# Expert weights in twenty places of 1 MB, with twelve transfers for an expert in place of six

## The diff under test

The ring keeps its size and its order but is cut into twenty places of 1 MB (256 rows of a matrix, two rows of 4 KB in each partition), and an expert's weights come in twelve transfers. TensorE waits for, and frees, each of the twelve parts by itself. The columns of the activations that belong to a part are picked with a stride of 2 in place of 4, to fit the new order of the rows. The additional arrival semaphores take over ten that the first stage used for other weights, so that their counts start at 32 (`before_parts`).

```diff
-PARTS = 10
+PARTS = 20
+PER_EXPERT = 12
...
-    n = 6 * e + k
+    n = PER_EXPERT * e + k
     return n % PARTS, n // PARTS + 1
...
-    a = 4 * PLACE[q]
-    return m.ring[:, a:a + 4, :]
+    a = 4 * PLACE[q // 2] + 2 * (q % 2)
+    return m.ring[:, a:a + 2, :]
...
 def load_ahead(sp, m, t, e, parts):
-    for k in parts:
-        q, _ = expert_part(e, k)
-        sp.dma_start(part_rows(m, q), expert_rows(t, e, k)).then_inc(m.part_in[q], 16)
+    for pair in parts:
+        for k in (2 * pair, 2 * pair + 1):
+            q, _ = expert_part(e, k)
+            sp.dma_start(part_rows(m, q), expert_rows(t, e, k)).then_inc(m.part_in[q], 16)
...
-    m.part_in = [m.lasting(f"part_in{q}") for q in range(PARTS)]
+    m.part_in = [m.lasting(f"part_in{q}") for q in range(PARTS - C - 2)] + moda_in + [modb_in[0], modb_in[4]]
+    m.before_parts = [0] * (PARTS - C - 2) + [32] * (C + 2)
...
-    w = t[("w_gate", "w_up", "w_down")[k // 2]]
-    k %= 2
+    w = t[("w_gate", "w_up", "w_down")[k // 4]]
+    k %= 4
...
-    return w[0, bass.ds(e, 1), k * 512:(k + 1) * 512, :].rearrange("e (p a) n -> p (e a) n", p=P)
+    return w[0, bass.ds(e, 1), k * 256:(k + 1) * 256, :].rearrange("e (p a) n -> p (e a) n", p=P)
...
-                if k < 5:
-                    sp.wait_ge(w_free, last * 5 + (k + 1))
+                if k < PER_EXPERT - 1:
+                    sp.wait_ge(w_free, last * (PER_EXPERT - 1) + (k + 1))
...
-                    if k < 4:
-                        used(k + 2, before)
+                    if k < 8:
+                        used(k + 4, before)
                     else:
-                        used(k - 4, after)
+                        used(k - 8, after)
...
+            def chunk(b):
+                return slice(b // 2 * 256 + b % 2, b // 2 * 256 + 256, 2)
...
-                    mm = pe.transpose(ps[:, TURN, b * P:(b + 1) * P], xrow[:, b:512:4], ident)
+                    mm = pe.transpose(ps[:, TURN, b * P:(b + 1) * P], xrow[:, chunk(b)], ident)
...
                 for c in range(C):
-                    if c % 4 == 0:
-                        arrived(v, turn, 2 * part + c // 4)
+                    if c % 2 == 0:
+                        arrived(v, turn, 4 * part + c // 2)
...
-                    if c % 4 == 3:
+                    if c % 2 == 1:
                         mm.then_inc(w_free, 1)
```

More of the change, by code:

```diff
@@ L313, in stage_first @@
                            "router_in"))
-    moda_in = [m.sem(f"moda_in{c}") for c in range(C)]
+    moda_in = [m.lasting(f"moda_part_in{c}") for c in range(C)]
     win_in = [m.sem(f"win_in{k}") for k in range(4)]
-    modb_in = {a: m.sem(f"modb_in{a}") for a in (0, 4, 8, 16)}
+    modb_in = {a: m.lasting(f"modb_part_in{a}") for a in (0, 4)} | {a: m.sem(f"modb_in{a}") for a in (8, 16)}
     m.toeplitz_out, m.brows_in = m.lasting("toeplitz_out"), m.lasting("brows_in")
-    m.part_in = [m.lasting(f"part_in{q}") for q in range(PARTS)]
+    m.part_in = [m.lasting(f"part_in{q}") for q in range(PARTS - C - 2)] + moda_in + [modb_in[0], modb_in[4]]
+    m.before_parts = [0] * (PARTS - C - 2) + [32] * (C + 2)
     rows_t, cols_ready, ssum, stds, rstds, normed, x_ps, silu_ready, silu_zero, mods_ps, mods_sb, moda_ps = (
@@ L1311, in expert_rows @@
 def expert_rows(t, e, k):
-    w = t[("w_gate", "w_up", "w_down")[k // 2]]
-    k %= 2
+    w = t[("w_gate", "w_up", "w_down")[k // 4]]
+    k %= 4
     if isinstance(e, int):
-        return w[0, e, k * 512:(k + 1) * 512, :].rearrange("(p a) n -> p a n", p=P)
-    return w[0, bass.ds(e, 1), k * 512:(k + 1) * 512, :].rearrange("e (p a) n -> p (e a) n", p=P)
+        return w[0, e, k * 256:(k + 1) * 256, :].rearrange("(p a) n -> p a n", p=P)
+    return w[0, bass.ds(e, 1), k * 256:(k + 1) * 256, :].rearrange("e (p a) n -> p (e a) n", p=P)
 def stage_experts(nc, m, t):
@@ L1370, in used, with load @@
             def used(k, last):
-                if k < 5:
-                    sp.wait_ge(w_free, last * 5 + (k + 1))
+                if k < PER_EXPERT - 1:
+                    sp.wait_ge(w_free, last * (PER_EXPERT - 1) + (k + 1))
                 else:
                     sp.wait_ge(down_ps, last + 1)
-            def load(e, v, before, after, parts=range(6)):
+            def load(e, v, before, after, parts=range(PER_EXPERT)):
                 for k in parts:
                     q, _ = expert_part(v, k)
-                    if k < 4:
-                        used(k + 2, before)
+                    if k < 8:
+                        used(k + 4, before)
                     else:
-                        used(k - 4, after)
+                        used(k - 8, after)
                     sp.dma_start(part_rows(m, q), expert_rows(t, e, k)).then_inc(m.part_in[q], 16)
@@ L1388, in load_one @@
                 load(e, e % TURN_EXPERTS, last_before(sp, e - 1), last_before(sp, e))
-            load(1, 1, None, last_before(sp, 1), (4, 5))
+            load(1, 1, None, last_before(sp, 1), range(8, PER_EXPERT))
             for e in range(2, TURN_EXPERTS):
@@ L1441, in arrived @@
                 q, times = expert_part(v, k)
-                pe.wait_ge(m.part_in[q], turn * (16 * 6 * TURN_EXPERTS // PARTS) + 16 * times)
+                pe.wait_ge(m.part_in[q], m.before_parts[q] + turn * (16 * PER_EXPERT * TURN_EXPERTS // PARTS) + 16 * times)
             def weights(v, n):
-                q, _ = expert_part(v, n // 4)
-                return part_rows(m, q)[:, n % 4, :]
+                q, _ = expert_part(v, n // 2)
+                return part_rows(m, q)[:, n % 2, :]
             def expand(bank, part, v, turn):
                 for c in range(C):
-                    if c % 4 == 0:
-                        arrived(v, turn, 2 * part + c // 4)
+                    if c % 2 == 0:
+                        arrived(v, turn, 4 * part + c // 2)
                     for half in range(2):
@@ L1493, in one_pass @@
                 for b in range(4):
-                    mm = pe.transpose(ps[:, TURN, b * P:(b + 1) * P], g[:, b:512:4], ident)
+                    mm = pe.transpose(ps[:, TURN, b * P:(b + 1) * P], g[:, chunk(b)], ident)
                 mm.then_inc(actT_ps, 1)
@@ L1500, in one_pass @@
                 for f in range(C):
-                    if f % 4 == 0:
-                        arrived(v, turn, 4 + f // 4)
+                    if f % 2 == 0:
+                        arrived(v, turn, 8 + f // 2)
                     for half in range(2):
@@ L1508, in one_pass @@
                         mm.then_inc(down_ps, 1)
-                    elif f % 4 == 3:
+                    elif f % 2 == 1:
                         mm.then_inc(w_free, 1)
@@ L1575, in _ @@
                 v.tensor_copy(now[:], m.pick[:, bass.ds(i + 1, 1)].to_broadcast([2 * EXPERTS, SLOTS])).then_inc(now_ok, 1)
-                v.wait_ge(w_free, i * 5 + 2)
+                v.wait_ge(w_free, i * (PER_EXPERT - 1) + 4)
                 v.wait_ge(actT_ps, i)
                 v.tensor_scalar(g, ps[:, G, :], LIMIT, None, ALU.min).then_inc(g_ok, 1)
-                v.wait_ge(w_free, i * 5 + 4)
+                v.wait_ge(w_free, i * (PER_EXPERT - 1) + 8)
                 v.tensor_scalar(u, ps[:, U, :], -LIMIT, LIMIT, ALU.max, ALU.min).then_inc(u_ok, 1)
@@ L3085, in program @@
     pad = m.sb("pad", [P, PAD])
-    m.ring = m.sb("ring", [P, 4 * PARTS, D])
+    m.ring = m.sb("ring", [P, 2 * PARTS, D])
     m.x = m.sb("x_sb", [P, QT, D])
```

## The computation

```python
def moe(h, w_router, b_router, w_gate, b_gate, w_up, b_up, w_down, b_down):
    logits = jnp.dot(h, w_router) + b_router          # h: 256 x 1024
    top_logit, top_idx = lax.top_k(logits, 4)
    gates = jax.nn.softmax(top_logit, axis=-1)
    ...
    def expert_block(args):
        xb, e = args
        g = jnp.minimum(xb @ w_gate[e] + b_gate[e], 7.0)
        u = jnp.clip(xb @ w_up[e] + b_up[e], -7.0, 7.0)
        act = g * jax.nn.sigmoid(1.702 * g) * (u + 1)
        return act @ w_down[e] + b_down[e]
    ...                                               # sum over the 4 experts of a token, weighted by its gates
```

## Baseline

| | before |
|---|---|
| time, median of 3 runs | 1827.34 us (1827.18 to 1827.76) |
| profiled execution: time, span | 1827.31 us, 1825.5 us |
| granted TensorE clock, mean | 0.994 |
| TensorE (PE) busy | 1787.0 us, 98% |
| VectorE (DVE), ScalarE (ACT) busy | 600.5 us, 368.6 us |
| read from HBM | 553.74 MB |
| expert weights: transfers | 3 x 64 of 2048 KB, 27.4 to 28.9 us from issue to landing |
| gate and up matmuls (L1453) | 468.0 us busy |
| down matmuls (L1504) | 233.9 us busy |

### Its profile

One profiled execution on the slowest core, in us unless ns is written; L12 is line 12 of the kernel. 1 busy time (PEld: TensorE's weight loads), 2 busy tenths in 40 slices (PEclk: granted clock), 3 DMA queues, 4 the chain that ended last, 5 costly groups with the idle time before them and its releaser, 6 DMA issues. The chain is left out here.

```text
span 1825.5 us, 22981 instructions
## 1 busy us (share of the span) xinstructions
PE 1787.0 (98%) x9119; PEld 958.3 (52%) x9120; DVE 600.5 (33%) x1261; ACT 368.6 (20%) x723; POOL 16.7 (1%) x18
## 2 busy tenths in 40 slices
PE   8999999999999999999999999999999999999998
PEld 6755433333333333333333335768995466699843
DVE  1755311111111101011011013544656543346555
ACT  2222311111111111111111113333120032222101
POOL 0000000000000000000000000000000000000001
PEclk9999899999999999999999999999999999999999
DMA  9936999999999999999999999623456443124352
GB/s 360 377 143 263 384 422 430 432 431 431 431 432 431 432 431 432 431 431 431 432 431 431 431 430 332 216 100 107 139 189 226 144 179 139 47 93 163 138 183 94
DMA packets 103662, 556.76 MB, mean 305 GB/s; under 512 B 17480, under 2 KB 32301, under 8 KB 77869
## 3 DMA queue, kind: packets, MB, share of 16 engines
q1 hardware_dynamic: 102676, 554.50, 75.4%
q10 hardware_dynamic: 922, 1.36, 0.2%
HBM read 553.74 MB, written 2.10 MB: 304 GB/s over the span
## 5 line engine op out<-in xcount | busy, mean ns | idle before, releaser
L1453 PE MATMUL ps<-ring,xs 128*64 128x512 f32 x2112 | 468.0, 594 | 9.2 <-DMA ring<-in_w_up 5.1
L1453 PEld LDWEIGHTS ps<-ring,xs 128*64 128x64 f32 x2112 | 150.9, 137 | 315.1 <-issue 292.5
L1504 PE MATMUL ps<-ring,actT 128*64 128x512 f32 x1056 | 233.9, 595 | 0.0
L2335 PE MATMUL ps<-ring 128*128 128x512 f32 x448 | 192.8, 592 | 0.0
L1578 DVE TENSOR_SCALAR hT<-ps 128x512 f32<-128x512 f32 x33 | 22.8, 692 | 450.1 <-PE ps L1453 450.1
L1504 PEld LDWEIGHTS ps<-ring,actT 128*64 128x64 f32 x1056 | 72.9, 137 | 158.7 <-issue 136.8
L2335 PEld LDWEIGHTS ps<-ring 128*128 128x128 f32 x448 | 84.9, 190 | 105.7 <-issue 105.7
L2070 PE MATMUL ps<-hT,ring 128*128 128x256 f32 x512 | 117.1, 383 | 2.7 <-ACT hT L1707 1.4
L1580 DVE TENSOR_SCALAR hT<-ps 128x512 f32<-128x512 f32 x33 | 22.8, 692 | 266.9 <-PE ps L1453 266.9
L2070 PEld LDWEIGHTS ps<-hT,ring 128*128 128x128 f32 x512 | 95.1, 190 | 20.2 <-issue 5.4
L2289 PE MATMUL ps<-hT,ring 128*128 128x128 f32 x768 | 93.4, 275 | 0.2 <-ACT hT L1707 0.2
(11 more groups left out here) (454 smaller groups left out, 1759.0 us busy)
## 6 DMA issues: line engine op xcount, KB each, us to landing
ring<-in_w_gate SPq DMA_DIRECT2D x64, 2048.0 KB, 28.9
ring<-in_w_up SPq DMA_DIRECT2D x64, 2048.0 KB, 27.4
ring<-in_w_down SPq DMA_DIRECT2D x64, 2048.0 KB, 28.8
ring<-in_mlp_w SPq DMA_DIRECT2D x16, 2048.0 KB, 8.3
ring<-in_mlp_w SPq DMA_DIRECT2D x32, 1024.0 KB, 5.4
ring<-in_w_mod SPq DMA_DIRECT2D x8, 2048.0 KB, 12.3
ring<-in_odd_w_in SPq DMA_DIRECT2D x6, 2048.0 KB, 12.2
ring<-in_w_mod SPq DMA_DIRECT2D x16, 512.0 KB, 10.9
```

Source lines behind the costliest of these rows:

```text
L1453: mm = pe.matmul(ps[SLOTS * half:SLOTS * (half + 1), bank, :], xs[:, c % 4, c // 4 * SLOTS:(c // 4 + 1) * SLOTS], weights(v, 8 * part + c) ...
L1504: mm = pe.matmul(ps[SLOTS * half:SLOTS * (half + 1), Y, :], actT[:, f % 4, f // 4 * SLOTS:(f // 4 + 1) * SLOTS], weights(v, 16 + f)[:, hal ...
L2335: return pe.matmul(product_bank(layer, n), token, weight, start=(c == 0), stop=(c == PAIRS - 1))
```

## On the chip

New time over old: 1.0035, so close to no change.

The changed kernel takes 1832.07 us (median of 20 runs), the kernel before, run again beside it, 1825.42 us (20 runs). One of the changed kernel's runs fell into a slow state and took 5104.34 us; the comparison leaves it out, and the median of the other 19 is 1831.81 us. The ratio is 1.0035, with a 95% interval of 1.0029 to 1.0041: 6.4 us slower. The profiled execution took 1832.5 us with a span of 1830.7 us, at a mean granted clock of 0.995, as before (0.994). Its span is 5.2 us longer than the 1825.5 us before.

What follows compares the result with a forecast made beforehand. TensorE bounds the expert stage while the ring is full, later the weight transfers at 431 GB/s. From 1827.3 us, 3.5 us for half parts came off and 0.7 us for the transfer rate was added: 1824.5 us, range 1820.5 to 1831.0.

Steps and rivals of the forecast that it cites:

- the forecast's own rival: Expert weight queue: halved rows or added completions lower 431 GB/s by 1.3%, adding 7.6 us; 1831.4 us; slower by over 0.2%: 0.24.
- the term for the transfer rate: Weight transfers between 211 and 795 us: 8 KB rows and doubled completions cost an estimated 0.1% of 585 us, 0.7 us.
- The step that counted 3.5 us for half parts: Expert stage: first place free 1.76 us earlier, and 1.76 us less matmul work behind the last byte when starved; 3.5 us saved.
- That nothing after the starved stretch would change the sum: After about 795 us TensorE is full again; nothing later gives back the 3.5 us gained by the starved stretch's end.
- two limits close together: Expert stage: TensorE sets the pace at 26.99 us an expert while the ring is full, later the transfers at 29.20 us.
- the pass of 26.99 us while TensorE sets the pace: Expert stage while the ring is full of weights loaded ahead: TensorE takes 26.99 us for an expert.
- the starved stretch as a place where the stream's rate is paid: From about 635 to 795 us TensorE waits for weights; slower transfers there would be all waiting.
- no cost of the added waits: TensorE's added waits lie inside a stream that shows no gap at a part's border; no cost counted.
- no waiting in the passes between the starved stretch and the end of the stage: Expert stage after about 795 us: TensorE's busy time fills its slice again.
- The half stride in the transposes' reads: Reads of the transposes: half the stride could add a little gain; no size given.

## Review

### Why the prediction was wrong

It forecast 1824.5 us, 2.8 us faster, in a range of 1820.5 to 1831.0. The kernel became 6.4 us slower, and its 1832.07 us lie outside. Two words recur below. An expert is starved when TensorE waits for its weights in that pass; in both kernels this stretch ends near 791 to 793 us. A refill is a transfer into a place of the ring that TensorE has freed; the first comes at about 215 us, after the queue has run dry.

**The main cause, which the forecast had sized at 0.1% and 0.7 us together with the doubled completions, is the halved row.** The change turns the 16 KB rows of the expert weights into 8 KB rows, and each row costs a DMA engine some 4.7 ns beside its bytes. With the rows alone halved, and the transfers, places and waits of before, the kernel took 1832.11 us (ratio 1.0037), as the whole change does (1832.07, 1.0035). A starved expert took 29.40 us instead of 29.18; with 4 KB rows it took 29.85 us and the kernel 1845.91 us. (For each expert a DMA engine moves 48 rows of 16 KB; 48 more rows cost 0.22 us and 144 more 0.67 us, which gives the 4.7 ns.) The change itself shows 29.44 us, 0.9% more; the last 0.04 us are its doubled completions. Over the 19.7 experts of the 575 us between the first refill and the end of the starved stretch, 0.26 us each make 5.1 us. That is an estimate of what the rate alone costs there. By the packet records the changed kernel had moved its first 232 MB of refills 4.2 us later than the kernel before, as it was 0.6 us ahead after the first 10 MB; with the rows alone halved it is 4.2 us too. Counted from the moment at which a whole first part is free, the end of the stretch came 2.9 us later than before in the changed kernel and 3.5 us later with the rows alone halved; the rest of the loss shows at the second stage, below. This was the forecast's own rival (a rate lower by 1.3%, 1831.4 us). It had the right mechanism. The failed step is the size of the term for the transfer rate, an allowance for which no row was given: 0.1% was allowed (0.6 us of the 585 us, where the forecast wrote 0.7) and 0.9% was measured.

The Trainium skill ("DMA: Bandwidth & Descriptors", section "Why small descriptors are slow (HBM only)") gives a fixed overhead of about 3 cycles for each packet, with 256-byte pieces as its example. The traces here agree in kind: a row has a price beside its bytes, some 4.7 ns on a DMA engine, and at rows of 8 KB it still decides 6 us of a kernel whose queue is full for most of the expert stage. That this price is that overhead is not shown.

**The step that counted 3.5 us for half parts failed as well:** 1.76 us as the first place is free earlier and the dry queue is refilled sooner, and 1.76 us as less matmul work is left behind the last byte. Its mechanisms exist. The first place is free 1.76 us earlier, and TensorE ends 1.7 us sooner behind its last wait. (The matmuls of a 2 MB part are 8; the 16 of the forecast are their records, and its 3.5 us for them is right at full clock.) But the changed kernel with its parts waited for and freed in pairs, as whole 2 MB, took 1831.53 us (ratio 1.0034), no more than the change. The earlier refill was gone after 10 MB, as the queue ran thin a second time (298 GB/s for 5 us, against 400 with pairs and 367 before). That its being fed in pieces, as TensorE freed them, is what made it run thin was argued from the traces and not tried alone. Of the gain behind the last wait 0.8 us was left, as the last landing came 0.9 us later: two of the 16 DMA engines landed their share of that part 1.2 us after the others, where with pairs none stood apart (one trace of each). They had fallen behind in the thin spell; why these two is open. The forecast treated a head start of the queue as kept until it is used. It was not.

**That nothing after the starved stretch would change the sum was the third miss.** The forecast ended its account with the starved stretch, at 795 us. The queue stays full to the end of the expert stage, so it is also late with what stands behind the expert weights. In the changed kernel TensorE enters the second stage 1 us later than its last pass would have it, and then waits 1.56 us for that stage's first weights: 3.0 us lost from the last pass to the end of the span (1830.7 - 1117.32 against 1825.5 - 1115.15). With only the rows halved it is 2.6 us (1831.4 - 1118.42): there the entry is not late and the wait is 2.39 us. So this too comes from the slower stream in the main; why the entry was late in the one trace is open.

The sum of the profiled executions: the expert stage began 0.8 us earlier in this one (its first pass's copy at 239.07 us instead of 239.89), the stretch from there to the end of the starved passes grew by 3.0 us, the second stage lost 3.0 us; 5.2 us in all, beside 6.4 us in the medians.

What held: two limits close together, TensorE and the stream of weights, the pass of 26.99 us while TensorE sets the pace (the same after), the starved stretch as a place where the stream's rate is paid, no cost of the added waits, and no waiting in the passes between the starved stretch and the end of the stage. The half stride in the transposes' reads showed nothing: a pass takes 26.98 to 26.99 us either way. With 4 KB rows, where those columns lie side by side (stride 1), it takes 26.90 us.

### What to carry to other kernels

When a queue is full all the time, count its pieces as well as its bytes: a piece of 16 KB cut in two added 4.7 ns here, against 611 ns for the whole piece, and that decided the sign of the change. Before finer granules are given credit, follow the head start they give to the place where it is used up; here it was gone some 20 us later. A stream that is behind is also behind with whatever stands next in its queue, so the account does not end where the waits of this stage end.

### What the runs showed that was not expected

- Transfers that cover 64 partitions run at half the rate: 219 GB/s instead of 431, with two of them back to back for the two halves, and 1208 ns for a 16 KB row instead of 611. The kernel took 2740.05 us. By the Trainium skill ("SBUF — State Buffer", section "Door 1: The DMA port swizzle") partitions 0 to 63 reach only 8 of 16 ports, with an asymptote of about 218 GB/s; the run agrees.
- After a dry spell the queue did not restart at its rate. In the kernel before, the first 16 rows of the refill took 1039 to 2219 ns; of those that started in the next 2 us the median was 611 ns again. In the changed kernel such a spell left two of the 16 DMA engines 1.2 us behind the others for the rest of the starved stretch, and a part counts as arrived only with the last of them.
- 1 MB transfers are not too small for a queue that holds others: 427 GB/s, 0.9% under 2 MB ones, and most of that 0.9% is the rows. The Trainium skill ("DMA: Bandwidth & Descriptors", section "Bandwidth") measures 341 GB/s for a transfer of 1 MB issued from GpSimd. The figure does not carry over to transfers of SyncE that follow each other; here each adds some 7 ns on a DMA engine.
